# The first layer norm of a decoder layer is moved from the attention queries' input to their output

## The chip, the cores and the metric

One core of one Trainium2 chip runs the whole kernel. The metric is the device time of one execution in microseconds (us). An execution is a single program on five engines: TensorE (PE, matmuls), VectorE (DVE), ScalarE (ACT), GpSimd (POOL) and SyncE (SP), which work in parallel, each through its own list of instructions in order, and wait for each other on semaphores.

## What is computed

The kernel is one decoder layer for 256 prompt tokens and 8 samples (264 columns), with 2048 features. The part around the change is this, with `ln_mix` as the first of three layer norms:

```python
x = layer_norm(ALPHA * x + mix, lp['ln_mix_g'], lp['ln_mix_b'])      # first norm
ca = memory_attention(x, mk, mv, lp['w_mq'], lp['w_mo'])             # q = x @ w_mq, softmax(q k^T) v, @ w_mo
x = layer_norm(ALPHA * x + ca, lp['ln_mem_g'], lp['ln_mem_b'])       # second norm
f = swiglu(x, lp['w_ffn_gate'], lp['w_ffn_up'], lp['w_ffn_down'])
```

with `layer_norm(x) = (x - mean) * rstd * g + b` over the 2048 features. `mk` and `mv`, the attention's keys and values of the prompt, are projections of 256 memory tokens and do not depend on `x`. The queries are 512 features wide (4 heads).

## The kernel before

Activations lie with features on the 128 partitions and tokens along the columns: `resid` (f32), and `xH`, `xL`, its split into a high and a low part, are 16 tiles of 128 x 264. A projection is cut into **units** of 128 x 1024 weights (four tiles of features by 256 outputs). Each unit passes through a ring of four slots: SyncE loads it into `raw` once the slot's last unit has been split (L347), ScalarE rounds it to `whi` (`split`, L849), once TensorE has used the slot's last unit (semaphore `used`), VectorE takes the rest, `wlo` (`split`, L1357), and TensorE then runs 24 matmuls on it: for each of 8 weight tiles, `whi` by the high part (L380), `whi` by the low part (L381), `wlo` by the high part (L382). So ScalarE and VectorE can be up to four units ahead of TensorE, and where one of them puts other work ahead of a `split`, that split is late. Four units make one block of 256 outputs, in a pair of banks (`M...` or `G...`).

The order of all this is written out by hand: the list of every engine is the order in which its instructions stand in its part of the program, and `split(n)` stands wherever the author put it. The stages around the change, by TensorE's list:

- The output projection of the mixer, 8 blocks (32 units). After each block VectorE adds it to the residual (L1771, L1773) and into the sums (L1798, L1807), and ScalarE squares it (L1087).
- The keys, 2 blocks. I call the units K0 to K7. They read `memH`, `memL` and do not need the norm. After K1, TensorE sums the statistics of the first norm over the partitions (`ln_folded`, L641), ScalarE and VectorE work out the mean and 1/sd (L1091, L1843, L1096, L1848).
- The queries, 2 blocks, units Q0 to Q7. Before Q0 to Q3 TensorE waits for one quarter each of the normalized, split input (`x_lo`). After Q6 it computes the scores of half of the samples (L677), which need the queries of block 0.
- The values, 2 blocks, units V0 to V7. After V0 come the prompt's scores (`scores`, L761), which need all queries (`q_ready`).
- The attention's output projection, 8 units, then the FFN.

The norm itself, for each quarter `c` (four tiles): VectorE multiplies by 1/sd and adds -mean/sd (`ln_scale`, L1854 and L1855, in place), ScalarE multiplies by `g` and adds `b` (`ln_affine`, L1103, in place, one instruction per tile), rounds it to `xH` (`ln_high`, L1110), and VectorE takes the rest to `xL` (`ln_low`, L1859). ScalarE reads the queries out of the banks (`queries`, L1142).

The second norm is already done in another way: `gain_high` (L1216) and `gain_low` (L1937) split `g * residual` while the residual is being made, the FFN's first products run on 266 columns (264 and the two columns `g` and `b`, which give W^T g and W^T b), and `fix` (L1970, L1972) puts the norm in on the product: `out * rstd + (W^T g) * (-mean * rstd)`, with `W^T b` as the bias of the next ScalarE instruction (L1241). ScalarE copies the two extra columns out first (`cols`, L1236).

## Time and profile before

| | |
|---|---|
| median of 3 runs | 2169.19 us (2169.09 to 2169.28) |
| the profiled execution | 2171.25 us, of which 2169.7 us from its first to its last instruction |
| busy: TensorE, VectorE, ScalarE | 2123.1, 1472.4, 1137.7 us |
| mean granted TensorE clock | 0.993 of full speed |

The busy time of an engine is the sum over its instructions. All times in the text count from the span's start, as the profile's do. Matmuls overlap each other: one takes 283 ns from start to end, and at full clock one starts every 0.12 us, so the distance between starts is the cost.

### The profile page before, as it was taken

The page shows a single profiled execution, that of the slowest core. Times are in us where ns is not written, and L with a number is a line of the kernel's source. Part 1 is how long each engine was busy: PE and PEld are TensorE (multiplying, and loading weights), DVE is VectorE, ACT ScalarE, POOL GpSimd, SP SyncE. Part 2 cuts the span into 40 slices and gives each one's busy share as a digit, 9 for nine tenths or more (in the row PEclk, how much of TensorE's full clock was granted, in tenths as well). Part 3 has the DMA queues.
Part 4 walks back from the last instruction along what each step waited for, and adds up shares of the span by engine and source line. Part 5 has one row for each costly group of instructions (what it writes and reads, how often), then busy time and mean ns, then how long its engine had stood idle before and what let it go on. Part 6 is the DMA issues. An engine that isn't in the chain of part 4 may idle for free.

```text
span 2169.7 us, 47717 instructions
## 1 busy us (share of the span) xinstructions
PE 2123.1 (98%) x17436; PEld 2096.3 (97%) x17436; DVE 1472.4 (68%) x2354; ACT 1137.7 (52%) x1672; POOL 155.3 (7%) x287
## 2 busy tenths in 40 slices
PE   8899999999999999999999989999999999999997
PEld 8899999999999999999999988999999999999996
DVE  7688778888697988544446674886666666444445
ACT  5565665666555554434344454666666665433333
POOL 0100000000001333000000000001111110000000
PEclk9999999999999999999999999999999999999998
DMA  6545554555556998555555555458878887555552
GB/s 244 191 176 191 185 179 159 176 184 184 173 166 216 319 292 288 178 183 176 182 178 200 191 212 209 155 184 294 283 276 289 282 277 257 180 180 180 177 183 99
DMA packets 123618, 451.78 MB, mean 208 GB/s; under 512 B 15928, under 2 KB 16056, under 8 KB 121976
## 3 DMA queue, kind: packets, MB, share of 16 engines
q1 hardware_dynamic: 100800, 365.08, 48.2%
q0 software_dynamic: 22736, 85.53, 12.6%
q8 instruction: 60, 0.98, 0.2%
q14 instruction: 22, 0.18, 0.0%
HBM read 427.87 MB, written 23.99 MB: 208 GB/s over the span
## 4 chain that ended last, share of the span: by engine, by line
PE 89%; DVE 6%; ACT 2%; DMA 2%; issue 1%; POOL 0%; SPq 0%; DVEq 0%; ACTq 0%; POOLq 0%
PE G L380 25%; PE G L381 25%; PE G L382 24%; PE M L380 3%; PE M L381 3%; PE M L382 3%; DVE sb_wlo L1357 2%; PE M L489 1%; ACT sb_resid L1103 1%; ACT sb_whi L849 1%; PE M L499 1%; DMA sb_cumbc<-scr_cum 1%; DMA sb_resid<-in_xT 0%; DVE sb_resid L1640 0%; DMA sb_rc<-in_rc 0%
## 5 line engine op out<-in xcount | busy, mean ns | idle before, releaser
L1357 DVE TENSOR_TENSOR sb_wlo<-sb_raw,sb_whi 128x1024 fp32r<-128x1024 f32 x688 | 835.8, 1223 | 615.4 <-ACT sb_whi L849 614.6
L849 ACT ACTIVATE sb_whi<-sb_raw 128x1024 fp32r<-128x1024 f32 x688 | 721.3, 1057 | 743.1 <-PE G L382 616.7
L380 PE MATMUL G<-sb_xH,sb_whi 128*128 128x264 f32 (+1 forms) x3072 | 877.6, 286 | 6.4 <-DVE sb_wlo L1357 4.6
L382 PE MATMUL G<-sb_xH,sb_wlo 128*128 128x264 f32 (+1 forms) x3072 | 872.8, 284 | 0.0
L381 PE MATMUL G<-sb_xL,sb_whi 128*128 128x264 f32 (+1 forms) x3072 | 872.4, 284 | 0.0
L380 PEld LDWEIGHTS G<-sb_xH,sb_whi 128*128 128x128 f32 x3072 | 579.2, 189 | 13.3 <-issue 4.8
L381 PEld LDWEIGHTS G<-sb_xL,sb_whi 128*128 128x128 f32 x3072 | 579.0, 188 | 0.1
L382 PEld LDWEIGHTS G<-sb_xH,sb_wlo 128*128 128x128 f32 x3072 | 578.7, 188 | 0.0
L381 PE MATMUL G<-sb_hL,sb_whi 128*128 128x264 f32 x704 | 200.2, 284 | 0.0
L382 PE MATMUL G<-sb_hH,sb_wlo 128*128 128x264 f32 x704 | 199.8, 284 | 0.0
L380 PE MATMUL G<-sb_hH,sb_whi 128*128 128x264 f32 x704 | 199.3, 283 | 0.0
L381 PE MATMUL G<-sb_yL,sb_whi 128*128 128x264 f32 x512 | 145.8, 285 | 0.0
L380 PE MATMUL G<-sb_yH,sb_whi 128*128 128x264 f32 x512 | 145.6, 284 | 0.0
L382 PE MATMUL G<-sb_yH,sb_wlo 128*128 128x264 f32 x512 | 145.6, 284 | 0.0
L380 PE MATMUL M<-sb_xH,sb_whi 128*128 128x264 f32 (+1 forms) x448 | 131.4, 293 | 8.9 <-DVE sb_wlo L1357 8.3
L380 PEld LDWEIGHTS G<-sb_hH,sb_whi 128*128 128x128 f32 x704 | 132.4, 188 | 0.0
L382 PEld LDWEIGHTS G<-sb_hH,sb_wlo 128*128 128x128 f32 x704 | 132.4, 188 | 0.0
L381 PEld LDWEIGHTS G<-sb_hL,sb_whi 128*128 128x128 f32 x704 | 132.1, 188 | 0.0
L381 PE MATMUL M<-sb_xL,sb_whi 128*128 128x264 f32 (+1 forms) x448 | 129.1, 288 | 0.0
L382 PE MATMUL M<-sb_xH,sb_wlo 128*128 128x264 f32 (+1 forms) x448 | 129.0, 288 | 0.0
L380 PEld LDWEIGHTS M<-sb_xH,sb_whi 128*128 128x128 f32 x448 | 86.4, 193 | 10.6 <-issue 9.2
L380 PEld LDWEIGHTS G<-sb_yH,sb_whi 128*128 128x128 f32 x512 | 96.6, 189 | 0.0
(368 smaller groups left out, 2973.2 us busy)
## 6 DMA issues: line engine op xcount, KB each, us to landing
sb_raw<-in_wstream SPq DMA_DIRECT2D x688, 512.0 KB, 3.7
sb_st<-in_state_ssd POOLq DMA_DIRECT2D x32, 512.0 KB, 6.0
out_new_ssd_s<-sb_st POOLq DMA_DIRECT2D x32, 512.0 KB, 3.7
sb_tmp<-in_state_ssd POOLq DMA_DIRECT2D x34, 256.0 KB, 4.9
sb_cumbc<-scr_cum POOLq DMA_DIRECT2D x8, 1024.0 KB, 4.8
sb_resid<-in_state_ssd POOLq DMA_DIRECT2D x30, 256.0 KB, 4.4
sb_kc<-in_kc POOLq DMA_DIRECT2D x2, 2048.0 KB, 11.6
sb_vc<-in_vc POOLq DMA_DIRECT2D x2, 2048.0 KB, 10.7
```

The lines of the kernel that those rows point to most:

```text
L380: pe.matmul(out, w, kH, start=start, stop=False)
L381: pe.matmul(out, w, kL, start=False, stop=False)
L382: return pe.matmul(out, wlo[:, slot, col:col + P], kH, start=False, stop=stop)
L489: pe.matmul(out, xdt[:, 0, h * 64:h * 64 + 64], MM[:, h % 3, 0:SEQ], start=True, stop=False)
L499: last = pe.matmul(M[2][:, j * P:j * P + P], xdt[:, b, j * P:j * P + P], Btok[:, b, :], start=b == 0, stop=b == 1)
L849: act.activation(whi[:, slot, :], raw[:, slot, :], ACT.Copy).then_inc(hi_ready, 1)
L1103: last = act.activation(resid[:, k, :], resid[:, k, :], ACT.Identity, scale=vcol(f"ln_{which}_g", k), bias=vcol(f"ln_{which}_b", k))
L1357: dve.tensor_tensor(wlo[:, slot, :], raw[:, slot, :], whi[:, slot, :].bitcast(F32), ALU.subtract)\
```

## The change

The first norm is done in the second one's way. While the mixer's output projection makes the residual, ScalarE (`gain_high(0, b)`) and VectorE (`gain_low(0, b)`) split `g * residual` block by block into `xH`, `xL`, with two columns for `g` and `b` (L1123 and L1846 in the changed kernel). The queries multiply that, over 266 columns. When a block of queries is finished, ScalarE copies the two extra columns (`query_columns`), VectorE multiplies by 1/sd and adds the mean's part (`fix`, now with the norm's number as its first argument), and ScalarE adds `W^T b` (`queries`, in place in `qT`). `ln_scale` and `ln_affine` of the first norm stay, since the next residual needs the normalized `x`, but nothing in the queries' matmuls waits for them, and `ln_high(0, c)` and `ln_low(0, c)` are gone. The splits of the weights stand elsewhere among this work. Before the second residual, VectorE waits for `xn_ready`, which ScalarE raises in `ln_affine`.

```diff
@@ TensorE: queries @@
-                block_units(xH, xL, KT, SETS[3 - b], before=lambda q: pe.wait_ge(s["x_lo"], 4 + q + 1),
+                block_units(xH, xL, KT, SETS[3 - b], n=T + 2, before=lambda q: pe.wait_ge(s["gd_lo"], 4 * (q + 1)),
...
@@ ScalarE: during the mixer's output projection @@
+            gain_columns_high(0)
             for b in range(8):
...
                 if b:
                     ln_squares(0, b - 1)
+                    gain_high(0, b - 1)
...
+            def query_columns(b):
+                finished(4)
+                act.activation(cols[:, b], PAIRS[3 - b][:, :, T:T + 2], ACT.Copy).then_inc(s["cols_ready"], 1)
+
             def queries(b):
-                finished(4)
                 for j in range(2):
-                    act.activation(qT[:, 2 * b + j, :], SETS[3 - b][j][:, 0:T], ACT.Copy).then_inc(s["q_ready"], 1)
+                    act.wait_ge(s["fixed"], 2 * b + j + 1)
+                    act.activation(qT[:, 2 * b + j, :], qT[:, 2 * b + j, :], ACT.Identity, bias=cols[:, b, j, 1:2])\
+                       .then_inc(s["q_ready"], 1)
...
             ln_squares(0, 7)
+            gain_high(0, 7)
             split(1)
             ln_mean(0)
             split(1)
             ln_sd(0)
-            split(1)
+            split(2)
+            keys(0)
+            split(2)
             ln_affine(0, 0)
-            ln_high(0, 0)
-            split(1)
-            keys(0)
-            for c in (1, 2, 3):
-                ln_affine(0, c)
-                ln_high(0, c)
-                split(1 if c < 3 else 2)
+            split(1)
+            ln_affine(0, 1)
+            split(1)
+            ln_affine(0, 2)
             keys(1)
-            split(4)
+            split(1)
+            ln_affine(0, 3)
+            split(3)
+            query_columns(0)
+            split(1)
             queries(0)
-            split(4)
+            split(3)
+            query_columns(1)
+            split(1)
             queries(1)
...
@@ VectorE @@
+            def gain_low(n, b):
+
+                for k in (2 * b, 2 * b + 1):
+                    dve.wait_ge(s["gd_hi"], KT * n + k + 1)
+                    dve.scalar_tensor_tensor(out=xL[:, k, 0:T], in0=resid[:, k, :], scalar=vcol(f"ln_{LN[n]}_g", k),
+                                             in1=xH[:, k, 0:T].bitcast(F32), op0=ALU.mult, op1=ALU.subtract)\
+                       .then_inc(s["gd_lo"], 1)
+
+            gain_columns_low(0)
             for b in range(8):
...
                 if b >= 2:
                     add_squares(0, b - 1)
+                if b:
+                    gain_low(0, b - 1)
             add_squares(0, 7)
             fold(0)
+            gain_low(0, 7)
...
+            def fix(n, k, pair, out):
+
+                dve.wait_ge(s["cols_ready"], t["cols"].add())
+                finished(4)
+                step(dve.tensor_tensor(out[:, :, :], PAIRS[pair][:, :, 0:T], both(RSTD[n]), ALU.mult))
+                for j in range(2):
+                    dve.scalar_tensor_tensor(out=out[:, j, :], in0=MEAN[n][:, :], scalar=cols[:, k, j, 0:1], in1=out[:, j, :],
+                                             op0=ALU.mult, op1=ALU.add).then_inc(s["fixed"], 1)
+                t["fixed"].add(2)
+
             split(2)
             ln_variance(0)
             split(1)
             ln_rstd(0)
-            ln_scale(0, 0)
-            split(1)
-            ln_scale(0, 1)
-            split(1)
-            ln_low(0, 0)
-            split(1)
-            ln_scale(0, 2)
-            ln_low(0, 1)
-            split(1)
-            ln_scale(0, 3)
-            ln_low(0, 2)
-            split(2)
-            ln_low(0, 3)
             dve.memset(flat(masked[:, :, :, :, :].rearrange("p a g j c -> p (a g) (j c)")), 0.0).then_inc(s["zeros"], 1)
-            split(8)
-            t["done"].add(16)
+            split(1)
+            for c in range(4):
+                ln_scale(0, c)
+                split(1)
+            split(4)
+            t["done"].add(8)
+            fix(0, 0, 3, qT[:, 0:2, :])
+            split(4)
+            fix(0, 1, 2, qT[:, 2:4, :])
+            split(1)
...
+                dve.wait_ge(s["xn_ready"], b + 1)
                 residual(1, b, PAIRS[b % 3])
```

Lines L849 and L1357 of before are L850 and L1376 in the changed kernel. ScalarE's list, from the second quarter's `ln_affine` (L1103, in the changed kernel L1104) to the queries of block 0. Before:

```order
L1103 ACTIVATE sb_resid<-sb_resid,sb_vec 128x264 x4
L1110 ACTIVATE sb_xH<-sb_resid 128x4x264
L849 ACTIVATE sb_whi<-sb_raw 128x1024
L1103 ACTIVATE sb_resid<-sb_resid,sb_vec 128x264 x4
L1110 ACTIVATE sb_xH<-sb_resid 128x4x264
L849 ACTIVATE sb_whi<-sb_raw 128x1024 x2
L1131 ACTIVATE sb_KTm<-M 128x256 x2
L849 ACTIVATE sb_whi<-sb_raw 128x1024 x4
L1142 ACTIVATE sb_qT<-M 128x264 x2
L1145 ACTIVATE sb_masked<-sb_qT 128x4x4
```

Now, from the last quarter's `ln_affine` to the queries of block 1:

```order
L1104 ACTIVATE sb_resid<-sb_resid,sb_vec 128x264 x4
L850 ACTIVATE sb_whi<-sb_raw 128x1024 x3
L1156 ACTIVATE sb_cols<-M 128x4
L850 ACTIVATE sb_whi<-sb_raw 128x1024
L1161 ACTIVATE sb_qT<-sb_qT,sb_cols 128x264 x2
L1165 ACTIVATE sb_masked<-sb_qT 128x4x4
L850 ACTIVATE sb_whi<-sb_raw 128x1024 x3
L1156 ACTIVATE sb_cols<-M 128x4
L850 ACTIVATE sb_whi<-sb_raw 128x1024
L1161 ACTIVATE sb_qT<-sb_qT,sb_cols 128x264 x2
```

The `xH` rows (L1110) between `ln_affine` and the splits are gone, and the read of the queries is cut in two, with one split of weights between `sb_cols` and `sb_qT`: for block 1 that is the split of V4.

VectorE's list, from the third quarter's `ln_scale` (L1854 and L1855, in the changed kernel L1892 and L1893) on. Before:

```order
L1854 TENSOR_TENSOR sb_resid<-sb_resid,sb_lrstd 128x1056
L1855 TENSOR_TENSOR sb_resid<-sb_resid,sb_mean 128x1056
L1859 TENSOR_TENSOR sb_xL<-sb_resid,sb_xH 128x4x264
L1357 TENSOR_TENSOR sb_wlo<-sb_raw,sb_whi 128x1024
L1854 TENSOR_TENSOR sb_resid<-sb_resid,sb_lrstd 128x1056
L1855 TENSOR_TENSOR sb_resid<-sb_resid,sb_mean 128x1056
L1859 TENSOR_TENSOR sb_xL<-sb_resid,sb_xH 128x4x264
L1357 TENSOR_TENSOR sb_wlo<-sb_raw,sb_whi 128x1024 x2
L1859 TENSOR_TENSOR sb_xL<-sb_resid,sb_xH 128x4x264
L1879 MEMSET sb_masked 128x2048
L1357 TENSOR_TENSOR sb_wlo<-sb_raw,sb_whi 128x1024 x8
```

Now:

```order
L1892 TENSOR_TENSOR sb_resid<-sb_resid,sb_lrstd 128x1056
L1893 TENSOR_TENSOR sb_resid<-sb_resid,sb_mean 128x1056
L1376 TENSOR_TENSOR sb_wlo<-sb_raw,sb_whi 128x1024
L1892 TENSOR_TENSOR sb_resid<-sb_resid,sb_lrstd 128x1056
L1893 TENSOR_TENSOR sb_resid<-sb_resid,sb_mean 128x1056
L1376 TENSOR_TENSOR sb_wlo<-sb_raw,sb_whi 128x1024 x5
L1904 TENSOR_TENSOR sb_qT<-M,sb_lrstd 128x528
L1906 SCALAR_TENSOR_TENSOR sb_qT<-sb_mean,sb_cols,sb_qT 128x264 x2
L1376 TENSOR_TENSOR sb_wlo<-sb_raw,sb_whi 128x1024 x4
L1904 TENSOR_TENSOR sb_qT<-M,sb_lrstd 128x528
L1906 SCALAR_TENSOR_TENSOR sb_qT<-sb_mean,sb_cols,sb_qT 128x264 x2
```

The `xL` rows are gone, the memset stands earlier (ahead of the split of K6), one split follows each quarter (of K7, Q0, Q1, Q2), and the two `fix` stand behind the splits of Q6 and of V2.

## Rows read from the trace of the kernel before

**Rows 1.** Page, part 1: busy time by engine (share of the span), instructions.

```profile
PE 2123.1 (98%) x17436; PEld 2096.3 (97%) x17436; DVE 1472.4 (68%) x2354; ACT 1137.7 (52%) x1672; POOL 155.3 (7%) x287
```

**Rows 2.** TensorE's groups, 1269.8 to 1310.6: busy us, mean ns, idle before, releaser.

```profile
L380 PE MATMUL M<-sb_xH,sb_whi 128*128 128x264 f32 x64 | 20.4, 320 | 8.3 <-DVE sb_wlo L1357 8.3
```

**Rows 3.** Timeline of TensorE in the queries: start, us, instruction, idle before it.

```profile
1269.83 0.36 PE L380 MATMUL M<-sb_xH,sb_whi 128*128 128x264 f32 x1 [0.17 <-DVE sb_wlo L1357]
...
1277.74 0.56 PE L380 MATMUL M<-sb_xH,sb_whi 128*128 128x264 f32 x1 [4.77 <-DVE sb_wlo L1357]
...
1285.66 0.56 PE L380 MATMUL M<-sb_xH,sb_whi 128*128 128x264 f32 x1 [3.33 <-DVE sb_wlo L1357]
```

**Rows 4.** Stretches: us, busy us (instructions) by engine, granted TensorE clock, DMA.

```profile
1150.80:1245.60 94.80, 94.80 (x776) 94.73 (x775) 62.21 (x68) 42.26 (x46) 2.16 (x4) 1.00 0.58 197
...
1277.60:1280.90 3.30, 3.16 (x14) 3.19 (x15) 3.27 (x3) 0.81 (x2) 0.00 (x0) 0.50 0.44 159
...
1284.50:1291.10 6.60, 5.44 (x25) 5.47 (x26) 6.22 (x6) 3.14 (x5) 0.00 (x0) 0.50 0.50 159
```

**Rows 5.** Timeline of ScalarE: K7's split, and what is ahead of Q1's split.

```profile
1262.79 1.04 ACT L849 ACTIVATE sb_whi<-sb_raw 128x1024 fp32r<-128x1024 f32 x1
...
1272.17 2.10 ACT L1103 ACTIVATE sb_resid<-sb_resid,sb_vec 128x264 f32<-128x264 f32 x4 [3.75 <-DVE sb_resid L1855]
...
1275.30 1.04 ACT L849 ACTIVATE sb_whi<-sb_raw 128x1024 fp32r<-128x1024 f32 x1
```

**Rows 6.** Timeline of VectorE: end of the sums, Q0's split, the third quarter's scaling.

```profile
1249.49 0.78 DVE L1814 TENSOR_TENSOR sb_sums<-sb_sums 128x264 f32<-128x264 f32 x2
...
1268.45 1.23 DVE L1357 TENSOR_TENSOR sb_wlo<-sb_raw,sb_whi 128x1024 fp32r<-128x1024 f32 x1 [2.20 <-ACT sb_whi L849]
1269.60 1.25 DVE L1854 TENSOR_TENSOR sb_resid<-sb_resid,sb_lrstd 128x1056 f32<-128x1056 f32 x1
1270.88 1.26 DVE L1855 TENSOR_TENSOR sb_resid<-sb_resid,sb_mean 128x1056 f32<-128x1056 f32 x1
```

**Rows 7.** Timeline of TensorE: `ln_folded` after K1, V0's start, the scores.

```profile
1251.33 1.05 PE L641 MATMUL G<-sb_sums,sb_ones 128*128 128x264 f32 x4
...
1307.74 0.28 PE L743 MATMUL G<-sb_whi,sb_memH 128*128 128x256 f32 x1
...
1310.61 3.61 PE L761 MATMUL M<-sb_KTm,sb_qT 128*128 128x256 f32 x16
```

**Rows 8.** Timeline of ScalarE: V3's split, and the queries of block 1.

```profile
1308.00 1.06 ACT L849 ACTIVATE sb_whi<-sb_raw 128x1024 fp32r<-128x1024 f32 x1 [3.92 <-PE M L382]
1308.97 0.65 ACT L1142 ACTIVATE sb_qT<-M 128x264 f32<-128x264 f32 x2
```

**Rows 9.** Groups in the second norm, 1350 to 1460 (columns as in rows 2).

```profile
L1937 DVE SCALAR_TENSOR_TENSOR sb_xL<-sb_resid,sb_vec,sb_xH 128x264 fp32r<-128x264 f32 x16 | 7.1, 485 | 0.3 <-ACT sb_xH L1216 0.3
...
L1970 DVE TENSOR_TENSOR sb_sgF<-M,sb_lrstd 128x528 f32<-128x528 f32 x1 | 0.7, 706 | 0.0
L1236 ACT ACTIVATE sb_cols<-M 128x4 f32<-128x4 f32 x2 | 0.3, 152 | 0.0
L1241 ACT ACTIVATE sb_sgF<-sb_sgF,sb_cols 128x264 f32<-128x264 f32 x6 | 2.8, 509 | 3.7 <-DVE sb_sgF L1972 3.7
```

**Rows 10.** VectorE's group of weight splits, 1150.8 to 1245.6, and its memset later.

```profile
L1357 DVE TENSOR_TENSOR sb_wlo<-sb_raw,sb_whi 128x1024 fp32r<-128x1024 f32 x32 | 38.8, 1222 | 32.5 <-ACT sb_whi L849 32.5
L1879 DVE MEMSET sb_masked<- 128x2048 f32 x1 | 1.8, 1765 | 0.4 <-issue 0.4
```

**Rows 11.** DMA: us to landing of weight loads (1245 to 1275, min/median/max), and of the key cache.

```profile
DMA to landing us min/median/max: 3.2/5.4/11.1
sb_kc<-in_kc POOLq DMA_DIRECT2D x2, 2048.0 KB, 11.6
```

**Rows 12.** TensorE after the values: a wait, and the stretch around it (columns as in rows 4).

```profile
1346.20 1.13 PE L728 MATMUL G<-sb_PT,sb_Vn 128*128 128x256 f32 x4 [1.86 <-ACT sb_Vn L1136]
1343.60:1349.20 5.60, 2.76 (x16) 2.00 (x14) 2.83 (x6) 3.78 (x9) 0.54 (x1) 1.00 0.55 142
```

More of the change, by code:

```diff
@@ L816, in _ @@
             pe.wait_ge(s["res_ready"], 8 + 6)
-            pair(2, 0, n=T + 2, ready=lambda q: pe.wait_ge(s["gd_lo"], 4 * (q + 1)),
+            pair(2, 0, n=T + 2, ready=lambda q: pe.wait_ge(s["gd_lo"], KT + 4 * (q + 1)),
                  between=lambda q: ln_folded(1) if q == 3 else None)
@@ L822, in _ @@
             with rounds(pe, FT // 2 - 3, t, dict(unit=8, sgm=2, h_read=2)):
-                pair(0, 1, ready=lambda q: pe.wait_ge(s["x_lo"], 8 + q + 1))
+                pair(0, 1, ready=lambda q: pe.wait_ge(s["x_lo"], 4 + q + 1))
             project(2, hH, hL, FT, 0, lambda q: pe.wait_ge(s["h_lo"], 4 * (q + 1)))
@@ L1098, in ln_affine @@
             def ln_affine(n, c, tiles=4):
-                which = ("mix", "mem", "ffn")[n]
+                which = LN[n]
                 act.wait_ge(s["zn_ready"], 4 * n + c + 1)
@@ L1111, in ln_high, with gain_columns_high, gain_high @@
                    .then_inc(s["x_hi"], 1)
+            def gain_columns_high(n):
+                for k, name in enumerate((f"ln_{LN[n]}_g", f"ln_{LN[n]}_b")):
+                    act.activation(xH[:, :, T + k:T + k + 1], vcol(name, 0, KT).rearrange("p (k o) -> p k o", o=1), ACT.Copy)\
+                       .then_inc(s["gb_hi"], 1)
+            def gain_high(n, b):
+                for k in (2 * b, 2 * b + 1):
+                    act.activation(xH[:, k, 0:T], resid[:, k, :], ACT.Copy, scale=vcol(f"ln_{LN[n]}_g", k))\
+                       .then_inc(s["gd_hi"], 1)
             sqrt_table()
+            gain_columns_high(0)
             for b in range(8):
@@ L1178, in _ @@
                 exps(h)
-            split(3)
+            split(2)
             act.wait_ge(s["smx_ready"], 1)
@@ L1212, in _ @@
             output_high(3)
-            def gain_high(b):
-                for k in (2 * b, 2 * b + 1):
-                    act.activation(xH[:, k, 0:T], resid[:, k, :], ACT.Copy, scale=vcol("ln_mem_g", k)).then_inc(s["gd_hi"], 1)
             sqrt_table()
-            for k, name in enumerate(("ln_mem_g", "ln_mem_b")):
-                act.activation(xH[:, :, T + k:T + k + 1], vcol(name, 0, KT).rearrange("p (k o) -> p k o", o=1), ACT.Copy)\
-                   .then_inc(s["gb_hi"], 1)
+            gain_columns_high(1)
             act.wait_ge(s["kv_out"], 32)
@@ L1228, in _ @@
                     ln_squares(1, b - 1)
-                    gain_high(b - 1)
+                    gain_high(1, b - 1)
             ln_squares(1, 7)
-            gain_high(7)
+            gain_high(1, 7)
             t["done"].add(8)
@@ L1932, in _ @@
             output_low(3, 5)
-            def gain_low(b):
-                for k in (2 * b, 2 * b + 1):
-                    dve.wait_ge(s["gd_hi"], k + 1)
-                    dve.scalar_tensor_tensor(out=xL[:, k, 0:T], in0=resid[:, k, :], scalar=vcol("ln_mem_g", k),
-                                             in1=xH[:, k, 0:T].bitcast(F32), op0=ALU.mult, op1=ALU.subtract)\
-                       .then_inc(s["gd_lo"], 1)
-            for k, name in enumerate(("ln_mem_g", "ln_mem_b")):
-                dve.wait_ge(s["gb_hi"], k + 1)
-                dve.tensor_tensor(xL[:, :, T + k:T + k + 1], vcol(name, 0, KT).rearrange("p (k o) -> p k o", o=1),
-                                  xH[:, :, T + k:T + k + 1].bitcast(F32), ALU.subtract)
+            gain_columns_low(1)
             for b in range(8):
@@ L1957, in _ @@
                 if b:
-                    gain_low(b - 1)
-            gain_low(7)
+                    gain_low(1, b - 1)
+            gain_low(1, 7)
             split(1)
@@ L1964, in _ @@
             fold(1)
-            def fix(k, pair, out):
-                dve.wait_ge(s["cols_ready"], t["cols"].add())
-                finished(4)
-                step(dve.tensor_tensor(out[:, :, :], PAIRS[pair][:, :, 0:T], both(RSTD[1]), ALU.mult))
-                for j in range(2):
-                    dve.scalar_tensor_tensor(out=out[:, j, :], in0=MEAN[1][:, :], scalar=cols[:, k, j, 0:1], in1=out[:, j, :],
-                                             op0=ALU.mult, op1=ALU.add).then_inc(s["fixed"], 1)
-                t["fixed"].add(2)
             def up_fixed(pair):
                 dve.wait_ge(s["h_hi"], START["h_hi"] + t["h"].now())
-                fix(1, pair, hf)
+                fix(1, 1, pair, hf)
                 dve.wait_ge(s["sgm"], START["sgm"] + t["sg"].add(2))
@@ L1996, in _ @@
             ln_rstd(1)
-            fix(0, 2, sgF)
+            fix(1, 0, 2, sgF)
             split(1)
@@ L2008, in _ @@
             split(1)
-            fix(0, 1, sgF)
+            fix(1, 0, 1, sgF)
             split(1)
@@ L2016, in _ @@
             split(4)
-            fix(0, 0, sgF)
+            fix(1, 0, 0, sgF)
             for c in range(4):
@@ L2207, in _ @@
             pool.dma_start(o["mem_v"], flat(Vn[:, :, :])).then_inc(s["kv_out"], 16)
-            pool.wait_ge(s["x_lo"], 12)
+            pool.wait_ge(s["x_lo"], 8)
             def load_pair(r, c):
```

15 lines of the change are left out of this document (11 added, 4 removed).

## The prediction

> **What bounds the kernel now.** I read the page first: TensorE is busy 2123.1 of 2169.7 us [rows 1]. All that can be won without fewer matmuls is TensorE's idle time and the time in which its clock is low. So the next views are TensorE's groups with their idle time, stage by stage, and in the queries the reader sees 8.3 us of idle in one group, put down to VectorE's `wlo` [rows 2]. The timeline splits it: 0.17 us before Q0, 4.77 before Q1, 3.33 before Q2 [rows 3]. It is the weights' split that is late, not the input (`x_lo`). ScalarE's timeline says why: it stood idle 3.75 us for VectorE's second step of the third quarter (L1855), then ran `ln_affine` (2.10 us) and `ln_high`, and only then split Q1's weights, from 1275.30 to 1276.34 [rows 5]; VectorE's part adds 1.22 us, and TensorE starts at 1277.74. VectorE in turn came to the third quarter's scaling at 1269.60, behind the split of Q0, which had itself waited 2.20 us for ScalarE [rows 6]. The two engines wait for each other around the norm, in three of its four quarters, and TensorE has the patience of four units only.
>
> The second part of the price is the clock. Behind the 4.77 us without a matmul the granted clock is 0.50 (1.2 GHz) from 1277.6 to 1280.9, and again, behind the 3.33 us, from 1284.5 to 1291.1 [rows 4]. TensorE is busy 3.16 + 5.44 = 8.6 us in them; at full clock (2.4 GHz) that work takes half, so the low clock costs 4.3 us.
>
> The Trainium skill (TensorE: Matmul & The Clock Gate, Terms) prices such a time at the whole throttled time multiplied by (1 - K/N), idle or not: 9.9 us at one half, 5.0 us. By it the sum below would come to 2158.8 us instead of 2159.5. The rows decide for 4.3, since the idle part of those stretches is in the 8.3 already.
>
> **The change part by part.**
>
> *Removed: 12.6 us.* The queries' matmuls now wait for `gd_lo`, which the residual alone gives. The last residual block is ready soon after the output projection ends at 1245.5, and Q0 starts at 1269.8 [rows 3]: about 18 us of slack. The splits of Q0 to Q3 stand behind one step of the norm each, as below, and no longer behind three. If both hold, 8.3 + 4.3 = 12.6 us go.
>
> *Added in the output projection: nothing.* ScalarE gets 16 instructions (L1123) and VectorE 16 like L1937, 7.1 us in all [rows 9], 0.9 per block. VectorE is busy 62.21 of 94.80 us there, ScalarE 42.26, and TensorE 94.80 [rows 4]; VectorE idles 32.5 us in front of its splits [rows 10], 4.1 per block. The gains lie in that idle time. Without the cover they would cost up to 7.
>
> *After the projection: nothing, narrowly.* VectorE's fold of the sums ended at 1250.27 [rows 6]; one `gain_low` pair ahead of it makes that 1251.1, and `ln_folded` wants it at 1251.33 [rows 7]. Slack 0.2, bounds 0 to 0.5 us. I take 0.
>
> *The splits of K3 to Q2 on VectorE: 0.5 us.* I lay VectorE's new list out with its own durations: fold until 1251.1, the last gains 1251.9, K3 and K4 (a split follows its forerunner by 1.15) 1254.2, the variance 1254.6, K5 1255.8, reciprocal and mean (1.8 + 0.43) 1258.1, the memset (1.77, [rows 10]) 1259.8, K6 1261.0. Then four times scaling (1.25 + 1.26 us, [rows 6]) and split: K7 at 1264.6, Q0 1268.3, Q1 1271.9, Q2 1275.6. TensorE wants them at 1266.7, 1269.7, 1272.6 and 1275.6: it eats 2.9 us per unit while VectorE needs 3.65, so the slack shrinks from 2.1 to 0 over four units, and Q3 (1276.8 against 1278.5) is safe again. There is one more delay. K7's and Q0's weights are loaded when K3 and K4 are split, and beside the 4 MB of key cache, which take 11.6 us, a load took up to 11.1 us where 3.2 is the least [rows 11]. K7's split on ScalarE started at 1262.79 before [rows 5] and can hardly start earlier now, so VectorE's split of K7 ends at about 1264.9 and all behind it 0.3 to 0.4 later: Q2 at 1276.0 and a wait of 0.4 to 0.5. Bounds: 0, if the loads land as before; 1.9 if K7's load lands 11.1 us after its later start (1264.0). I take 0.5.
>
> *ScalarE's splits: nothing.* Its four `ln_high` (about 1 us each) are gone, and Q2 now stands behind the first quarter, Q3 behind the second, Q4 behind the third. Laid out in the same way they start at 1268, 1271 and 1275, one to five us ahead of VectorE's or TensorE's need.
>
> *The read of the queries.* Block 0 has cover: after Q3, columns, `fix` and bias take 5 us, and the sample scores that need them come after Q6, 8.8 us later. Block 1 has not. Count from V0's start (1307.74 before, [rows 7]). ScalarE splits V3 from 0.26 to 1.23 (1308.00 to 1308.97, [rows 8]), copies the columns in 0.15, done at 1.4. VectorE's `fix` takes 0.71 and two times 0.45 (0.49 each, overlapping; [rows 9]), done at about 3.1. But ScalarE has the split of V4 ahead of the bias, and V4's slot is V0's: it waits for V0's end at 2.87 (1310.61, [rows 7]), starts at 3.1 and is done at 4.1. Then two biased passes, 0.9 to 1.0 us as L1241's pairs (0.51 each, [rows 9]) where the plain read took 0.65: 5.0. TensorE wants the scores at 2.87. **A new wait of 2.2 us before the scores.** Bounds: 1.3, if the bias costs only the 0.65 and the split starts at once; 2.6 with slower hand-overs. Queued behind it are ScalarE's `masked` copy and its table load for the exponentials (needed 1.8 us after the scores begin, done 1.5 after), so nothing else is late.
>
> *Columns:* 192 matmuls by 2 columns, 0.8 ns each at 2.4 GHz: 0.2 us. *`xn_ready` in front of the second residual:* raised some 60 us earlier. VectorE is the slow engine in that stage, so eight waits could show; each split already carries satisfied waits and still follows its forerunner after 1.15 us, less than its own duration [rows 6]. 0, at most 0.5. *GpSimd and SyncE* wait for the same moments as before (`x_lo` 8 is the old 12, since four of the counts are gone); the value cache's first half is asked for earlier, and nobody wants it earlier relative to the scores.
>
> Sum: -12.6 + 0.5 + 2.2 + 0.2 = **-9.7 us**. The profiled execution took 2171.25 us and would take 2161.5; the median of the runs is 2.06 lower, 2169.19, and gives 2159.5 us.
>
> **The rivals.** A measurement of this kernel can tell about 0.2% (4.3 us) from no change.
>
> *The splits are late all the same* (10%). For it: the trace names `wlo` and not `x_lo`, and in the new list VectorE is slower than TensorE for four units, so each us by which the chain starts later is a us of wait at Q2. Against it: the slack above is worked out from rows and no engine waits for the other inside the norm any more. With the start 1.5 us later the waits are 2.0: 2161.0 us; the low clock stays away with so short ones.
>
> *The new wait trips the clock* (9%). For it: idle of 3.33 and 4.77 us did. Against it: 1.86 us of idle, in a stretch in which TensorE was busy 2.76 of 5.60 us, left the clock at 1.00 [rows 12]. Price: one low stretch as in [rows 4], 3.3 us at half speed, 1.7 us; two, 3.4: 2161.2 to 2162.9. The Trainium skill's rule (TensorE: Matmul & The Clock Gate, HAM oscillation) that idle gaps between bursts of matmuls bring the throttle back speaks for this rival in kind; this trace has it at the long gaps and not at the short one.
>
> *Slower* (3%): the gains in the output projection hold VectorE up. `gain_low` of a block waits for ScalarE's `gain_high`, which stands behind four splits of its own; VectorE's next splits are queued behind it. TensorE is untouched while that wait and the 0.9 us fit into the 4.1 us of idle per block, so a wait of 3.2 us is free; from 4.6 us on, seven blocks lose more than the 9.7 us. At 6 us it is 7 x 2.8 - 9.7 = +9.9: 2179 us. Against it: ScalarE reaches its gains about 2.5 us before VectorE, which has the residual and the sums (2.8 us) first.
>
> *No change to be told* (4%): the waits only move, by a cause I do not see, such as weight loads that land still later; 2165 to 2170.
>
> **How the numbers follow.** The forecast has 74%: 2159.5 us, with 2157.5 to 2161.5 as its own range (scores' wait 1.3 to 2.6, Q2's 0 to 1.0, about half a us on the low clock, and the spread of the runs). The range of 8 in 10 reaches to the first two rivals, 2157.0 to 2163.0. Faster than 2164.9: 74 + 10 + 9 = 93%; within 0.2%: 4%; slower: 3%.
>
> **What would show it.** TensorE's groups in the queries: idle of 0 to 1 us before L380 in place of 8.3, clock 1.00 throughout, Q0 to the scores in some 31 us where it took 40.8. One wait of about 2.2 us before L761, with ScalarE's `qT` as releaser. In the output projection TensorE still 94.8 of 94.8, VectorE about 69. After the scores the same waits as before [rows 12], some 10 us earlier. Idle in front of Q0 to Q3 above 2 us, or a clock of 0.50 behind the scores, would prove me wrong, as would any idle before 1245.

## The result, and the profile after

| | before | after |
|---|---|---|
| median of 12 runs each, side by side, us | 2169.73 (2168.74 to 2172.51) | 2164.18 (2162.76 to 2166.33) |
| ratio of the times (95% interval) | | 0.9974 (0.9966 to 0.9982) |
| profiled execution: time, span, us | 2171.25, 2169.7 | 2165.49, 2163.9 |

The change makes the kernel 5.55 us (0.26%) faster. 9.7 had been forecast, and the time lies outside the range. The two profiled executions differ by 5.8 us, so they can be compared stage by stage. The table gives the start of TensorE's first matmul of each stage.

| stage (first matmul) | before, us | after, us | after - before |
|---|---|---|---|
| K0 | 1245.57 | 1245.86 | +0.29 |
| Q0 | 1269.83 | 1269.89 | +0.06 |
| V0 | 1307.74 | 1297.03 | -10.71 |
| scores | 1310.61 | 1302.09 | -8.52 |
| transposed probabilities | 1328.06 | 1319.65 | -8.41 |
| attention's output projection (O0) | 1349.18 | 1341.24 | -7.94 |
| matmuls on the second gains (`xH`) | 1375.23 | 1369.44 | -5.79 |
| last sums | 2150.73 | 2144.97 | -5.76 |

Until the scores the gain is 8.5 us, what was forecast less 1.2. Then 2.6 us are lost again between the probabilities and the end of the output projection, and behind that nothing changes any more. The page of after:

```profile
PE 2126.1 (98%) x17436; PEld 2098.2 (97%) x17436; DVE 1477.1 (68%) x2374; ACT 1140.4 (53%) x1688; POOL 155.3 (7%) x287
```

TensorE is 3.0 us longer busy than in [rows 1], with as many instructions. The timeline of TensorE in after, from Q0 to the scores (columns as in [rows 3]):

```profile
1269.89 0.36 PE L381 MATMUL M<-sb_xH,sb_whi 128*128 128x266 f32 x1
...
1273.49 0.36 PE L381 MATMUL M<-sb_xH,sb_whi 128*128 128x266 f32 x1 [0.41 <-DVE sb_wlo L1376]
...
1277.09 0.36 PE L381 MATMUL M<-sb_xH,sb_whi 128*128 128x266 f32 x1 [0.40 <-DVE sb_wlo L1376]
...
1297.03 0.28 PE L744 MATMUL G<-sb_whi,sb_memH 128*128 128x256 f32 x1
...
1302.09 1.13 PE L762 MATMUL M<-sb_KTm,sb_qT 128*128 128x256 f32 x4 [2.02 <-ACT sb_qT L1161]
```

The waits of 4.77 and 3.33 us in [rows 3] are down to 0.41 and 0.40. The new wait stands before the scores, 2.02 us. A wait costs a little more than its number: the matmuls before and behind Q1's are 0.69 us apart at the start, where 0.12 is their usual distance, so each of the two short waits is worth 0.57. Stretches of after (columns as in [rows 4]): the projection, the queries, scores to values, and what follows.

```profile
1150.80:1245.60 94.80, 94.80 (x775) 94.73 (x774) 67.44 (x82) 47.19 (x61) 2.16 (x4) 1.00 0.60 195
1269.90:1302.10 32.20, 29.37 (x250) 27.73 (x249) 20.85 (x21) 19.12 (x32) 0.54 (x1) 1.00 0.70 240
1302.10:1339.20 37.10, 35.24 (x381) 32.69 (x381) 18.39 (x40) 17.49 (x41) 1.60 (x3) 1.00 0.57 192
1339.20:1346.00 6.80, 5.82 (x25) 5.13 (x24) 1.15 (x4) 2.24 (x6) 0.00 (x0) 0.50 0.40 142
1346.00:1369.40 23.40, 23.20 (x188) 22.86 (x187) 19.32 (x28) 14.56 (x23) 0.00 (x0) 1.00 0.33 113
```

The projection is as full as before and VectorE's 5.2 us more there cost nothing. In the queries the clock is 1.00 throughout. But from 1339.2 to 1346.0 it is 0.50 (1.2 GHz), in a place where before had 1.00 [rows 12]. What TensorE did ahead of it, in the waits of after from 1140 to 1460 (us in total, times, longest):

```profile
PE M L762 <- ACT sb_qT L1161: 2.0, 1, 2.0
PE G L729 <- ACT sb_Vn L1151: 1.9, 1, 1.9
PE M L642 <- DVE sb_sums L1833: 1.0, 1, 1.0
PE G L381 <- ACT sb_oH L1221: 1.0, 1, 1.0
PE M L381 <- DVE sb_wlo L1376: 0.8, 2, 0.4
```

The 1.9 before the weighted sums of the values and the 1.0 before O0 are the same waits as before [rows 12], neither longer nor shorter, and now a low clock stands behind them. On ScalarE, after shows K7's split and, later, the split of V4 and the queries' bias:

```profile
1263.83 1.06 ACT L850 ACTIVATE sb_whi<-sb_raw 128x1024 fp32r<-128x1024 f32 x1 [6.85 <-DMA sb_raw<-in_wstream]
...
1300.17 1.06 ACT L850 ACTIVATE sb_whi<-sb_raw 128x1024 fp32r<-128x1024 f32 x1 [1.76 <-PE G L746]
1301.13 0.90 ACT L1161 ACTIVATE sb_qT<-sb_qT,sb_cols 128x264 f32<-128x264 f32 x2
```

K7's split waited for its weights' load and came one us later than in [rows 5]; V4's split stands between the finished `fix` and the bias, as the prediction laid it out. VectorE in after, the places that answer to [rows 6]:

```profile
1250.40 0.78 DVE L1833 TENSOR_TENSOR sb_sums<-sb_sums 128x264 f32<-128x264 f32 x2
...
1258.41 1.76 DVE L1914 MEMSET sb_masked<- 128x2048 f32 x1 [0.49 <-DVE sb_mean L1887]
...
1264.92 1.23 DVE L1376 TENSOR_TENSOR sb_wlo<-sb_raw,sb_whi 128x1024 fp32r<-128x1024 f32 x1 [1.22 <-ACT sb_whi L850]
1266.06 1.25 DVE L1892 TENSOR_TENSOR sb_resid<-sb_resid,sb_lrstd 128x1056 f32<-128x1056 f32 x1
...
1268.53 1.22 DVE L1376 TENSOR_TENSOR sb_wlo<-sb_raw,sb_whi 128x1024 fp32r<-128x1024 f32 x1
...
1272.12 1.22 DVE L1376 TENSOR_TENSOR sb_wlo<-sb_raw,sb_whi 128x1024 fp32r<-128x1024 f32 x1
...
1298.44 0.71 DVE L1904 TENSOR_TENSOR sb_qT<-M,sb_lrstd 128x528 f32<-128x528 f32 x1 [3.89 <-ACT sb_cols L1156]
1299.19 0.90 DVE L1906 SCALAR_TENSOR_TENSOR sb_qT<-sb_mean,sb_cols,sb_qT 128x264 f32<-128x264 f32 x2
```

K7's split waited 1.22 us for ScalarE and ran at 1264.92; the splits of Q0, Q1 and Q2 follow every 3.6 us. Two questions are left: what makes the two short waits, and whether the low clock at 1339 belongs to the change.

### The profile page after: what moved, and what is told of

Its sections match the earlier page's. It is cut to its first block, busy times and chain, and to the rows that moved or that the text cites. A ratio compares the mean times of both kernels' runs of the same rounds, so it can differ in the third digit from the quotient of the medians.

```text
span 2163.9 us, 47756 instructions
## 1 busy us (share of the span) xinstructions
PE 2126.1 (98%) x17436; PEld 2098.2 (97%) x17436; DVE 1477.1 (68%) x2374; ACT 1140.4 (53%) x1688; POOL 155.3 (7%) x287
## 4 chain that ended last, share of the span: by engine, by line
PE 89%; DVE 6%; DMA 2%; ACT 1%; issue 1%; POOL 0%; SPq 0%; DVEq 0%; ACTq 0%; POOLq 0%
PE G L381 25%; PE G L382 25%; PE G L383 25%; PE M L381 3%; PE M L382 3%; PE M L383 3%; DVE sb_wlo L1376 2%; PE M L490 1%; PE M L500 1%; DMA sb_cumbc<-scr_cum 1%; ACT sb_whi L850 1%; ACT sb_resid L1104 1%; DMA sb_raw<-in_wstream 0%; DVE sb_resid L1659 0%; DMA sb_rc<-in_rc 0%
## 5 line engine op out<-in xcount | busy, mean ns | idle before, releaser
L1376 DVE TENSOR_TENSOR sb_wlo<-sb_raw,sb_whi 128x1024 fp32r<-128x1024 f32 x688 | 836.1, 1223 | 597.5 <-ACT sb_whi L850 596.2
L850 ACT ACTIVATE sb_whi<-sb_raw 128x1024 fp32r<-128x1024 f32 x688 | 721.5, 1057 | 746.8 <-PE G L383 618.4
L382 PEld LDWEIGHTS G<-sb_yL,sb_whi 128*128 128x128 f32 x512 | 96.3, 188 | 0.0
```

The source lines that it names most:

```text
L382: pe.matmul(out, w, kL, start=False, stop=False)
L850: act.activation(whi[:, slot, :], raw[:, slot, :], ACT.Copy).then_inc(hi_ready, 1)
L1376: dve.tensor_tensor(wlo[:, slot, :], raw[:, slot, :], whi[:, slot, :].bitcast(F32), ALU.subtract)\
```

## Experiments

Each was timed in five rounds beside before, on one chip per group; the ratio is to before, with its 95% interval. Before took 2170.86 us in the first group (1 to 4), 2171.06 in the second (5 to 8) and 2170.90 in the third (9 to 11). The intervals of experiments 1 to 4 and 7 to 10 overlap, and experiment 4 lies 1.8 us below experiment 1 though none of its waits changed. So two of these medians that differ by one or two us are a hint and no proof. Firmer is one length in the profiles (experiments 5 and 6 are edits of the kernel before, the others of the changed one): from the transposed probabilities to the matmuls on the second gains, which holds the two waits behind the values and the output projection.

| profile | the two waits behind the values | probabilities to second gains, us | low clock behind them |
|---|---|---|---|
| before; experiment 5 | open | 47.17; 47.19 | no |
| after | open | 49.79 | yes |
| experiments 1, 4, 7, 8, 10 | open | 48.86, 48.83, 48.54, 48.74, 49.78 | yes |
| experiment 3 | open | 47.18 | no |
| experiments 2, 6, 9, 11 | filled (9: the first alone) | 47.17, 47.21, 47.18, 47.19 | no |

**1. The changed kernel again.** No edit.

> The changed kernel once more, unaltered, to see what of its trace belongs to the kernel and what to the run. Theory A (the missing gain is a low TensorE clock that the old short waits behind the values, 1.9 and 1.0 us, bring on in some executions and not in others): the waits in front of Q1 and Q2 (0.4 us each), before the scores (2.0) and behind the values (1.9, 1.0) come back to 0.1 us, while the low stretches of the clock lie elsewhere than at 1339 to 1346 or are fewer, and among the timed runs the short ones have a mean clock of 0.995, the long ones 0.992. Theory B (the low stretch behind the values belongs to the changed kernel, since it comes to those waits 8.5 us earlier): a low stretch of some 7 us stands at 1339 again. Both: median 4 to 7 us below before.

Measured: 2164.92 us (2161.23 to 2167.81, 8 runs), ratio 0.9972 [0.9961, 0.9982]. Its profile from 1335 on:

```profile
1335.20:1338.60 3.40, 1.54 (x14) 1.30 (x12) 1.43 (x2) 2.45 (x6) 0.00 (x0) 1.00 0.43 154
1338.60:1342.00 3.40, 3.40 (x8) 2.32 (x8) 0.98 (x4) 0.38 (x1) 0.54 (x1) 0.50 0.68 183
1342.00:1345.40 3.40, 2.42 (x19) 2.28 (x19) 0.72 (x3) 2.10 (x5) 0.00 (x0) 0.99 0.32 130
```

The first row is the stretch with the 1.9 us wait, the second has the low clock. It is there again, half as long. The runs spread over 6.6 us, and the fastest of them has a mean clock of 0.996, the slowest 0.993: how much clock an execution loses differs from one to the next.

**2. The two waits behind the values filled with matmuls on constants** (`idle_matmuls`), whose result nothing reads.

```diff
+            pe.wait_ge(s["pt_ready"], 3)
+            idle_matmuls(12)
             weighted(2)
             weighted(3)
+            idle_matmuls(5)
             pe.wait_ge(s["o_hi"], MH + 1)
```

> The changed kernel with matmuls of constants, whose result nobody reads, in TensorE's two waits behind the values: 12 ahead of the third head's weighted sum, 5 ahead of the output projection. They fit into the waits, so they cost nothing by themselves. Theory A and B (the low clock behind the values is brought on by these two waits and costs 2.2 to 2.6 us where it falls): no low stretch between 1335 and 1350, the output projection of the attention (8 units) in 27 to 28 us where the changed kernel's profile had 28.2, and a median 1 to 2.6 us below the changed kernel's, 2161.5 to 2163; the spread of the runs gets narrower. Rival (the low clock has another cause, or costs only the time of the waits): the stretch is there again and the median is that of the changed kernel.

Measured: 2162.57 us (2162.03 to 2163.09, 5 runs), ratio 0.9964 [0.995, 0.9977], 2.3 us below experiment 1. In its profile:

```profile
1335.92 1.71 PE L760 MATMUL G<-sb_pivot,sb_ones 128*128 128x264 f32 x12
1338.02 1.13 PE L729 MATMUL G<-sb_PT,sb_Vn 128*128 128x256 f32 x4 [0.40 <-ACT sb_Vn L1159]
...
1339.66 0.96 PE L760 MATMUL G<-sb_pivot,sb_ones 128*128 128x264 f32 x5
1341.00 0.36 PE L381 MATMUL G<-sb_oH,sb_whi 128*128 128x264 f32 x1 [0.37 <-issue]
```

Nothing else changed: the weighted sums and O0 start when they did, within 0.25 us. But the clock stays at 1.00, and the matmuls on the second gains start at 1367.05 where after has 1369.44. From the probabilities on it takes 47.17 us, as before the change, where after took 49.79: 2.6 us were the low clock's in after. The five runs lie within 1.1 us, and seven of the eight of experiment 1 lie above all five.

**3. V4's split behind the queries' bias, on ScalarE.**

```diff
             query_columns(1)
-            split(1)
             queries(1)
+            split(1)
```

> The changed kernel with one edit: on ScalarE the split of V4 stands behind the biased queries of block 1, no longer between the columns and the queries. Theory (the 2.0 us wait before the scores is set by V4's split, which waits for V0's end and then takes 1.0 us): the wait becomes 1.0 us, the scores begin 4.1 us after V0 and not 5.1, and the median falls by 1.0 us. Rival (VectorE's fix sets it): no change, since the fix is done at 3.1 in both. A third possibility, slower by up to 0.5: the exponentials' table load is now behind V4's split and late for the first head.

Measured: 2161.57 us (2159.99 to 2164.23, 5 runs), ratio 0.9961 [0.9947, 0.9974]. The scores in its profile:

```profile
1300.79 0.92 PE L762 MATMUL M<-sb_KTm,sb_qT 128*128 128x256 f32 x3 [0.61 <-ACT sb_qT L1161]
```

The wait is 0.61 where it was 2.02, and the scores start 1.3 us earlier. V4's split stood in the way, as said, and it cost 1.4 us where 1.0 was expected. The low clock behind the values is missing in this profile, although the waits of 1.86 and 0.98 us are as in after, only 1.3 us earlier; so the median falls by 3.4 us against experiment 1, more than the 1.4 of the wait.

**4. The memset behind the norm's steps, on VectorE.**

```diff
             ln_rstd(0)
-            dve.memset(flat(masked[...]), 0.0).then_inc(s["zeros"], 1)
             split(1)
...
             t["done"].add(8)
+            dve.memset(flat(masked[...]), 0.0).then_inc(s["zeros"], 1)
```

> The changed kernel with one edit: VectorE's memset of the masked tile stands behind the split of Q6, where VectorE waits for the first block of queries, and no longer ahead of the split of K6. Theory (the waits in front of Q1 and Q2 are VectorE's chain of scaling and splits, started late by the memset's 1.76 us): both waits, together 0.8 us of idle and 1.1 of distance between starts, are gone, Q0 to V0 takes 26.0 us in place of 27.1, median 1.1 us lower. Rival (the chain hangs on the load of K7's weights, which land at 1263.8 whatever VectorE does before): K7's split on VectorE starts at 1264.9 as before, the waits stay, no change.

Measured: 2163.11 us (2162.7 to 2167.05, 8 runs), ratio 0.9969 [0.9959, 0.998]. VectorE in its profile:

```profile
1260.26 1.26 DVE L1893 TENSOR_TENSOR sb_resid<-sb_resid,sb_mean 128x1056 f32<-128x1056 f32 x1
1264.95 1.23 DVE L1376 TENSOR_TENSOR sb_wlo<-sb_raw,sb_whi 128x1024 fp32r<-128x1024 f32 x1 [3.43 <-ACT sb_whi L850]
```

VectorE is early by two us and then stands idle 3.43 us, where it stood idle 1.22 in after; K7's split runs at 1264.95, as before the edit (1264.92), and Q1 and Q2 wait 0.8 us as before. My theory that VectorE's list sets those waits fell; the rival, K7's late weights, holds.

**5. The kernel before, its two long waits in the queries filled with matmuls on constants.**

```diff
+                if b == 0 and q == 0:
+                    pe.wait_ge(s["var_ready"], 1)
+                    idle_matmuls(34)
+                elif b == 0 and q == 1:
+                    idle_matmuls(24)
```

> The kernel before with matmuls of constants, whose result nobody reads, in the waits of the queries: 34 ahead of Q1 (4.1 us of the 4.8), 24 ahead of Q2 (2.9 of the 3.3). The waits' lengths stay, the clock should not fall. It prices the low clock by itself. Theory (the low clock in the queries costs 4.3 us, half of TensorE's 8.6 busy us in the low stretches): clock 1.00 from Q0 to the scores, 36.5 us between them where the kernel before took 40.8, median 4.3 us below before (2166). Rival (it is priced by the whole low time, 9.9 us at one half): 5.0 us below. Second rival (a faster Q1 only meets VectorE's late splits sooner, and the wait before Q2 takes back what the clock gave in Q1): 2.7 us below, since the 1.6 us gained in Q1 turn into a longer wait before Q2.

Measured: 2169.04 us (2167.36 to 2170.64, 11 runs), ratio 0.9991 [0.9982, 1.0]. Its timeline of TensorE:

```profile
1268.31 0.36 PE L380 MATMUL M<-sb_xH,sb_whi 128*128 128x264 f32 x1 [0.17 <-DVE sb_wlo L1371]
...
1271.29 4.30 PE L753 MATMUL G<-sb_pivot,sb_ones 128*128 128x264 f32 x34
...
1276.24 0.36 PE L380 MATMUL M<-sb_xH,sb_whi 128*128 128x264 f32 x1 [0.65 <-DVE sb_wlo L1371]
1279.24 3.08 PE L753 MATMUL G<-sb_pivot,sb_ones 128*128 128x264 f32 x24
1284.17 0.36 PE L380 MATMUL M<-sb_xH,sb_whi 128*128 128x264 f32 x1 [1.85 <-DVE sb_wlo L1371]
```

The clock is 1.00, Q0 to the scores takes 38.30 us where it took 40.78 [rows 3, 7]: 2.5 us, where halving the busy time in the low stretches gives 4.3. The faster Q1 finds Q2's weights no earlier: Q2 waits 1.85 us behind 3.08 us of filling, 4.9 in all where [rows 3] have 3.33. Q2 starts 7.93 us behind Q1, as it did in before (7.92), and the 2.5 us all lie behind Q2's start (22.44 us to the scores, in before 24.95). So idle time and clock are not two sums of their own. The low clock in Q1 only shortened the wait that followed it, as the second rival said; the median is 2.0 us below before's.

**6. The kernel before, its two waits behind the values filled.** The edit of experiment 2 on before.

> The kernel before with matmuls of constants in the two waits behind the values only, 12 and 5, as they were put into the changed kernel. Theory B (the low clock behind the values belongs to the changed kernel's timing: before, these waits rarely bring it on): median that of before, within 0.7 us. Theory A (it falls at these waits in some executions of either kernel): median 1 to 2 us below before, with a narrower spread.

Measured: 2170.51 us (2168.59 to 2172.84, 11 runs), ratio 0.9998 [0.9989, 1.0007]. No gain can be seen, though the interval reaches down to 2.4 us. With the two profiles in which these waits stand open at a clock of 1.00 (before and experiment 5) it speaks for a loss that only the changed kernel has.

Its profile shows something else. This edit left the queries alone, and yet they do not run as in [rows 3, 4]:

```profile
1278.82 0.56 PE L380 MATMUL M<-sb_xH,sb_whi 128*128 128x264 f32 x1 [4.77 <-DVE sb_wlo L1365]
1286.74 0.36 PE L380 MATMUL M<-sb_xH,sb_whi 128*128 128x264 f32 x1 [2.30 <-DVE sb_wlo L1365]
1278.70:1284.20 5.50, 5.38 (x24) 5.34 (x24) 3.57 (x3) 3.00 (x5) 0.00 (x0) 0.50 0.29 95
1286.70:1309.20 22.50, 22.46 (x201) 21.43 (x202) 13.35 (x11) 10.62 (x16) 0.54 (x1) 1.00 0.75 253
```

All of Q1 ran at half clock, the wait before Q2 was only 2.30 us, and behind it the clock was 1.00. Q2 still starts 7.92 us behind Q1, and Q0 to the scores takes 38.28 us, as long as experiment 5 with the clock at 1.00 throughout. So a low clock in front of a producer that is late anyway cost nothing here; the one behind Q2's wait, with no wait behind it, cost the 2.5 us. It also says that the queries of before take 40.78 us in one execution and 38.28 in another.

**7. No columns.** The queries over 264 columns (`n=T + 2` left out); `query_columns` copies two other columns instead. The kernel leaves out `W^T g` and `W^T b`, so its queries are wrong.

> The changed kernel with the queries' matmuls over 264 columns instead of 266; the two columns of the gain and the bias are not computed, and the last two sample columns stand in for them, so the queries come out wrong and everything else is in place. Theory (the two columns cost 0.8 ns each at full clock): 0.2 to 0.4 us less from Q0 to V0, not to be seen in the median. Rival (266 columns are dearer than the two more columns, 0.1234 us per matmul where the queries before had 0.1213): 0.4 us or more from Q0 to V0, against 27.1.

Measured: 2164.53 us (2160.01 to 2166.53, 6 runs), ratio 0.9968 [0.9956, 0.998]. Q0 to V0 takes 26.78 us where it took 27.14: the 192 matmuls with two columns less save 0.36, where 0.2 was forecast. In the median it cannot be told.

**8. The key cache's second half asked for behind the queries.**

```diff
             for half in range(2):
+                if half == 1:
+                    pool.wait_ge(s["q_ready"], 2)
                 pool.dma_start(kc[:, 2 * half:2 * half + 2]...
```

> The changed kernel with one edit: GpSimd asks for the second half of the key cache (2 MB) only once the queries of block 0 are ready, not together with the first half at the end of the output projection. Theory (VectorE's chain to Q2 hangs on the load of K7's weights, which takes 10.5 us beside the 4 MB of key cache and lets ScalarE split K7 only at 1263.8): K7's load takes 4 to 7 us, ScalarE splits K7 before 1262, VectorE's K7 split starts at 1263.7 and not 1264.9, the waits in front of Q1 and Q2 are gone, Q0 to V0 26.0 us in place of 27.1, median 1.1 us lower. Rival (the chain's own length sets it): waits as before. Possible harm: the second half lands beside the loads of V3 and V4 and shows in front of the values.

Measured: 2163.5 us (2161.22 to 2164.7, 5 runs), ratio 0.9962 [0.9948, 0.9976]. K7's splits on ScalarE and on VectorE:

```profile
1257.42 1.06 ACT L850 ACTIVATE sb_whi<-sb_raw 128x1024 fp32r<-128x1024 f32 x1 [1.69 <-DMA sb_raw<-in_wstream]
1262.37 1.22 DVE L1376 TENSOR_TENSOR sb_wlo<-sb_raw,sb_whi 128x1024 fp32r<-128x1024 f32 x1
```

ScalarE still waits for K7's load, but only until 1257.42, where after has 1263.83, and VectorE no longer waits for ScalarE; TensorE's waits before Q1 and Q2 are gone, and Q0 to V0 takes 25.94 us (27.14 in after). The load of K7's weights beside both halves of the cache was the cause. Of the 1.2 us the scores take back more than all. In the same profile the scores' wait is as before the edit:

```profile
1299.53 0.74 PE L762 MATMUL M<-sb_KTm,sb_qT 128*128 128x256 f32 x1 [2.02 <-ACT sb_qT L1161]
```

and the stretches right behind it and behind the values are these:

```profile
1299.60:1303.00 3.40, 3.40 (x8) 2.73 (x9) 0.86 (x2) 1.97 (x5) 0.00 (x0) 0.50 0.95 394
1337.20:1340.60 3.40, 3.27 (x8) 2.03 (x7) 0.80 (x3) 0.47 (x2) 0.48 (x1) 0.50 0.60 189
```

Behind the 2.02 us wait the clock is now 0.50, where after had 1.00 behind the same wait: scores to probabilities 19.24 us, in after 17.56. And a stretch behind the values is low too. With one profile it stays open whether the edit brought the low clock behind the scores or the execution did.

**9. Only the first of the two value waits filled** (12 matmuls).

> The changed kernel with the 12 matmuls of constants in the first of the two waits behind the values (1.9 us) and none in the second (1.0 us). Theory (the longer wait brings the low clock on): no low stretch near 1339, median as with both filled, about 2.3 us below the changed kernel's. Rival (the two together, or the second): a low stretch from about 1338, median as the changed kernel's.

Measured: 2162.07 us (2161.04 to 2163.32, 5 runs), ratio 0.9961 [0.9948, 0.9975]. Around the waits and behind them:

```profile
1332.00:1345.50 13.50, 11.94 (x88) 10.96 (x87) 4.98 (x10) 6.44 (x14) 0.54 (x1) 1.00 0.37 118
1345.50:1370.00 24.50, 24.50 (x201) 24.37 (x200) 22.51 (x34) 16.66 (x29) 0.00 (x0) 1.00 0.41 135
```

The 0.98 us wait before O0 is left as it was, and the clock stays at 1.00. In this profile the wait of 1.0 us alone brings no low clock, and the median is no higher than with both filled.

**10. Three moves together:** those of experiments 3, 4 and 8, without added matmuls.

> The changed kernel with three edits that move work and add none: V4's split behind the queries, the memset behind Q6's split, the second half of the key cache later. Theory: each takes its wait away (before the scores 1.3 us, before Q1 and Q2 1.2 us), so Q0 to the scores takes 29.5 us in place of 32.2 and, if the clock behind the values stays high as in the run with V4's split moved, the median is 2.5 to 5 us below the changed kernel's, near 2160.5. Rival: the clock falls behind the values or the scores in this timing, and the median is 1 us below the changed kernel's at best.

Measured: 2162.83 us (2162.27 to 2163.6, 5 runs), ratio 0.9964 [0.995, 0.9978]. In its profile the probabilities start at 1316.74, 2.9 us earlier than in after, and all of this is still there at the last sums. But the clock is low again for 6.8 us from 1336.2, as in after. Q0 to the scores takes 29.44 us, as expected; the median is 2.3 us above the 2160.5 that was expected with the clock held.

**11. The same with the waits filled:** 6 matmuls on constants before the scores, 12 and 5 behind the values.

> The same three moves, with matmuls of constants (their result is read by nobody) in TensorE's waits before the scores (6), and behind the values (12 and 5). Theory (what is left of the missing gain is the clock): no low stretch from 1240 to 2140 beside the one at 622, span about 2158.5, median 2159 to 2161 with the narrowest spread, and below the version without them where that one has low stretches. Rival (the added matmuls get in the way of real ones): waits filled but the median 0.5 to 1 us above it.

Measured: 2159.26 us (2158.6 to 2161.67, 5 runs), ratio 0.9949 [0.9935, 0.9963]: 11.6 us faster than before, and the best version here. Its waits, as above:

```profile
PE M L642 <- DVE sb_sums L1842: 1.0, 1, 1.0
PE M L381 <- DVE sb_xL L1855: 0.5, 1, 0.5
PE G L729 <- ACT sb_Vn L1160: 0.4, 1, 0.4
```

The matmuls on the second gains start 6.2 us earlier than in after; 0.7 of it was there in the projection already and isn't the edits'. Against experiment 10, which differs in the filling alone, it is 3.6 us: all five runs lie below all five of experiment 10, and of the 3.3 us between the two profiles at the second gains 2.6 lie behind the probabilities, where the low clock was. This pair shows most plainly what the filling is worth.

## Why the prediction was wrong

*The step that failed* is the last one: "After the scores the same waits as before", with the clock at 1.00 as in [rows 12]. The sum has no term for a low clock there; it was put at nothing. The waits are the same to 0.1 us, but the clock isn't. It falls behind them in six profiles of the changed kernel and its variants with both waits open (after, experiments 1, 4, 7, 8 and 10); it does not in experiment 3, in the kernel before (before and experiment 5), or in the profiles with the wait filled (2, 6, 9, 11). Its price: 2.6 us in the profiles of after and of experiment 10, 1.4 to 1.7 in those of experiments 1, 4, 7 and 8, where the low stretch is shorter; and, each median taken against its own before, 2.4 us in experiment 2 and 2.9 in experiment 9 against experiment 1. That a wait of 1.86 us "left the clock at 1.00" was read from one profile of one kernel, and taken for a property of the wait. It was one of that wait at that time.

The rival *the new wait trips the clock* had the mechanism and named the wrong wait. The new one of 2.02 us before the scores left the clock at 1.00 in after; in experiment 8 it did trip it. The old ones did in six of the seven profiles of the changed kernel that have them open. The Trainium skill (TensorE: Matmul & The Clock Gate, HAM oscillation) warns that idle gaps between bursts of matmuls bring the throttle back; in kind this trace agrees, but the gaps of 1.9 and 1.0 us that do it in after don't in before, so the gaps alone do not tell when. By the Trainium skill's pricing (TensorE: Matmul & The Clock Gate, Terms), 6.8 us at one half would cost 3.4; half the busy time in the stretch is 2.9; measured between the stages around it are 2.6.

*Removed, 12.6 us: held against the profile that it was read from.* From Q0 to V0 after gains 10.77 us; with the two remaining waits (2 x 0.57) and the columns (0.4) added again that is 12.3. Both waits and the low clock were gone at once. The working priced the clock at 4.3 as a sum of its own, and experiment 5 shows that the clock alone would have given 2.5: of the two stretches the first cost nothing. And the profile of experiment 6, with nothing changed in this stage, is 2.5 us shorter there; against an execution of that kind the change removes 9.8. How many of before's runs are of either kind is not known, so a part of the missing gain may lie there and not behind the values.

*Output projection and end of the sums: nothing, held.* TensorE stays at 94.8 of 94.8 us, and `ln_folded` starts 5.75 us behind K0 as it did before.

*Splits of K3 to Q2: the place was right, the size was not.* 0.5 us was forecast, 1.1 came, inside its bounds. The sum had put Q2's start late by VectorE's list plus "0.3 to 0.4" for K7's load. It was the load altogether: VectorE's list had 1.2 us to spare in front of K7's split, and two more with the memset away changed nothing (experiment 4); with less of the cache on its way the waits are gone (experiment 8). The prediction had this cause among its bounds, with K7's split on ScalarE at 1264.0; it came at 1263.83. The Trainium skill (DMA: Bandwidth & Descriptors, Issuing engines are not separate DMA queues) states that transfers of all issuing engines share the same 16 DMA engines; experiment 8 agrees, since a transfer asked for by GpSimd held up a load asked for by SyncE.

*The read of the queries, 2.2 us: held.* V0 to the scores took 2.87 us and takes 5.06, 2.19 more, and experiment 3 takes 1.3 to 1.4 of it away with the one split that was named. *Columns:* 0.4 in place of 0.2; a matmul starts every 123.4 ns where it was 121.3, which makes 0.40 over 192.

The sum with the measured sizes: -12.3 + 1.1 + 2.2 + 0.4 = -8.6 at the scores (-8.58 counted from Q0), and 2.6 for the low clock: -6.0. The profiled executions differ by 5.8, the medians by 5.55 and, in experiment 1, by 5.9. Of the 3.9 us by which the forecast was off for the profiled execution, the clock behind the values has two thirds.

*Left open:* what in the placing of the same two waits decides. Experiment 3 moved them 1.3 us earlier and its profile has no low clock, experiments 8 and 10 by 0.9 and 2.9 and they have one; single profiles of kernels whose runs spread by several us can't tell a rule from chance. The mixer's part ahead of the change has such a stretch too, at about 622 us, in eight of the thirteen profiles. It is missing in before and in experiments 5, 7, 8 and 9; of these, experiment 5 reaches K0 1.5 us earlier than before, and experiments 8 and 9 reach it 1.3 and 2.2 us earlier than after. Such differences ahead of the change are part of the spread of all medians here.

## What to carry to other kernels

In these profiles the length of a wait alone did not decide whether a low clock followed: the same 1.9 us had one at one moment and none at another. When a change moves a stage, each wait behind it of one or two us must be priced once with the clock held and once with it lost, and the range must reach over both. A dozen matmuls on constants in such a wait held the clock here at no measurable cost. A gain in one stage can be taken back by the next producer's lateness: what a low clock costs is counted only up to the next wait, and idle and clock of one chain are counted together. Where a split waits for its weights, look first at what else is being loaded in that moment.
